# A macaron decoder layer on eight cores: tokens transposed on the host, two of 22 first-FFN units multiplied directly

## What was changed

The host also hands over x transposed and cut into the four blocks (`x_t`), which are loaded straight into place, so that TensorE turns no token of the first FFN. The blocks are multiplied by the gain (one value per partition) but not by the token's root mean square; units 0 and 1 are both multiplied directly in 512-column matmuls, unit 0 block by block as they land. The rows of x are still loaded, after the blocks, for the squares. The roots are spread over all partitions by two float32 matmuls with ones (`spread_rstd`), copied to `x_rstd`, and every gate result is multiplied by them on VectorE ahead of its Silu; the up results are not, and the factor is put in with the post norm's. The seven-product scheme starts with unit 2, and t1 to t4 are made of whole blocks.

```diff
+            every = slice(0, NK // 2)
+            sp.dma_start(gain_cols[:, :], a["ffn1_pre_g"]).then_inc(first_pieces, 16)
+            unit_half(0, 0, first_pieces)
+            x_block_load(0, slice(0, 2), x_block[0])
+            x_block_load(0, slice(2, 4), x_pair[1])
+            x_block_load(1, every, x_block[1])
+            unit_half(0, 1, unit_full[0])
+            for b in range(2, 4):
+                x_block_load(b, every, x_block[b])
+            unit_load(1)
+            sp.wait_ge(x_pair[1], 16)
+            for n in range(2):
+                x_pair_load(n)
+            unit_load(2)
+            for n in range(2, 4):
+                x_pair_load(n)
...
# ScalarE
+            def block_hi(b):
+                act.wait_ge(x_block[b], 16)
+                for k in range(NK // 2):
+                    act.activation(block_raw(b)[:, k, :], block_raw(b)[:, k, :], ACT.Copy, scale=block_gain(b, k))\
+                       .then_inc(norm0["x_scaled"], 1)
+                    act.wait_ge(norm0["x_scaled"], NK // 2 * (b - 1) + k + 1)
+                    act.activation(block_part(b, 0)[:, k, :], block_raw(b)[:, k, :], ACT.Copy).then_inc(norm0["hi"], 1)
...
+            first_left_hi(0, 0)
+            first_left_hi(0, 2)
+            b11_hi()
+            block_hi(1)
+            first_left_hi(0, 1)
+            first_left_hi(0, 3)
+            for b in range(2, 4):
+                block_hi(b)
             for b in range(4):
+                first_left_hi(1, b)
+            for t in range(4):
+                x_square(t)
...
# VectorE
+            first_left_lo(0, 0)
+            first_left_lo(0, 1)
+            b11_lo()
+            block_lo(1)
+            first_left_lo(0, 2)
+            first_left_lo(0, 3)
+            block_lo(2)
+            block_lo(3)
+            minus_t1_raw()
+            for n in range(4):
+                first_left_lo(1, n)
...
+                if p in HID_ORDER and not is_up:
+                    scale = x_rstd[:, t * HALF:(t + 1) * HALF]
+                    if p in QUARTER:
+                        dve.wait_ge(ffn[done], u - 1)
+                    dve.tensor_tensor(gate, gate if p in QUARTER else unit_bank(u, p), scale, ALU.mult)\
+                       .then_inc(ffn["scaled"], 1)
...
# GpSimd, behind the first FFN
+                after(pool, pool.tensor_scalar(left_half, left_half, right_half, x_ratio[:, t:t + 1], ALU.add, ALU.mult))
                 after(pool, pool.tensor_scalar(left_half, left_half, 1.0 / D, EPS, ALU.mult, ALU.add))
-                after(pool, pool.tensor_scalar(left_half, right_half, 1.0 / D, left_half, ALU.mult, ALU.add))
-                pool.tensor_tensor(rstd[:, t:t + 1], left_half, half_pow[:, 0:1], ALU.pow).then_inc(norm1["rstd_y"], 1)
+                after(pool, pool.tensor_tensor(left_half, left_half, half_pow[:, 0:1], ALU.pow))
+                pool.tensor_tensor(rstd[:, t:t + 1], left_half, rstd[:, NT + t:NT + t + 1], ALU.mult)\
+                    .then_inc(norm1["rstd_y"], 1)
...
# TensorE
-            for n in range(4):
-                turn_x(n)
-            first_unit(0)
-            turn_x(4)
-            turn_x(5)
-            first_unit(1)
-            turn_x(6)
-            turn_x(7)
-            first_unit(2)
-            first_unit(3)
...
+            def first_block(b):
+                h, t = divmod(b, 2)
+                pe.wait_ge(ffn["first_lo"], 2 * (h + 1))
+                for k in range(NK // 2):
+                    pe.wait_ge(norm0["lo"], NK // 2 * b + k + 1)
+                    for c in range(2):
+                        lh, ll = (first_left(0, 2 * c + h, part)[:, k * P:(k + 1) * P] for part in range(2))
+                        rh, rl = (block_part(b, part)[:, k, :] for part in range(2))
+                        mm = split3(pe, bank(FIRST_BANKS[c, t]), lh, ll, rh, rl, h == 0 and k == 0,
+                                    h == 1 and k == NK // 2 - 1, True)
                 mm.then_inc(ffn["first"], 1)
...
+            def spread_rstd(t):
+
+                pe.wait_ge(norm0["diagonals"], t + 1)
+                pe.matmul(bank(SPREAD_BANKS[t]), ones, diagonals, start=True, stop=True).then_inc(norm0["spread"], 1)
+
+            for b in range(4):
+                first_block(b)
+            second_part(0, 0)
+            second_part(1, 0)
+            spread_rstd(0)
+            second_part(0, 1)
+            pe.wait_ge(ffn["scaled"], 1)
+            spread_rstd(1)
+            pe.wait_ge(norm0["row"], 1)
+            second_part(1, 1)
```

More of the change, by code:

```diff
@@ L184, in build @@
         GATHER_START = (1, 2, 5)
-        products = [(1, 1)]
-        for u in range(1, UNITS):
+        products = [(2, 1)]
+        for u in range(2, UNITS):
             products += [(u, 2), (u, 6), (u, 5), (u, 7)] + [(u + 1, 1)] * (u + 1 < UNITS) + [(u, 4), (u, 3)]
@@ L222, in right, with block_raw, block_part, block_gain @@
             return rights[:, RIGHTS.index(name), part, :, :]
[L225 to L251, removed]
+        X_BLOCKS = ("b11", "b12", "b21", "b22")
+        FIRST_BANKS = {(0, 0): 3, (1, 0): 6, (0, 1): 5, (1, 1): 7}
+        SECOND_BANKS = {(0, 0): 4, (1, 0): 0, (0, 1): 1, (1, 1): 2}
+        FIRST_PARTS = [(c, t) for t in range(2) for c in range(2)]
+        SPREAD_BANKS = (2, 3)
+        def block_raw(b):
+            return (rights_raw[RIGHTS.index("t2")][:, 0], b12_raw, rights_raw[RIGHTS.index("t4")][:, 0], b22_raw)[b]
+        def block_part(b, part):
+            return right("t3" if b == 1 else X_BLOCKS[b], part)
+        def block_gain(b, k):
+            kk = b // 2 * (NK // 2) + k
+            return gain_cols[:, kk:kk + 1]
+        def t_raw(name):
+            return rights_raw[RIGHTS.index(name)][:, 1]
+        def first_left(u, b, part):
+            return left_ring[:, 4 * u + b, part, :]
         FIRST_HALF, LAST_HALF = range(NT // 2), range(NT // 2, NT)
@@ L400, in build @@
         MERGE_COL, Y_COL, H_COL = 2, 2 * NT, 2 * NT + 6
-        x_tile = [sem(f"x_tile{t}") for t in range(4)]
+        x_pair = [sem(f"x_pair{t}") for t in range(2)]
+        x_block = [sem(f"x_block{b}") for b in range(4)]
+        first_pieces = sem("first_pieces")
         resid_full = [sem(f"resid_full{u}") for u in range(2)]
         mem_full = sem("mem_full")
-        ffn = sems("ffn", "first_hi", "first_lo", "first", "left_hi", "left_lo", "sums", "product", "p1", "u2", "u3", "c11",
+        ffn = sems("ffn", "first_hi", "first_lo", "first", "scaled", "left_hi", "left_lo", "sums", "product", "p1", "u2", "u3", "c11",
                    "c22", "c12", "gate", "hid", "hid_sums", "stored", "raw", "down_sums", "rights_stored")
@@ L457, in _, with x_pair_load, x_block_load, unit_half @@
         def _(sp):
[L458 to L462, removed]
+            def x_pair_load(n):
+                if n >= 2:
+                    sp.wait_ge(norm0["sum_h"], 2 * (n - 1))
+                for t in (2 * n, 2 * n + 1):
+                    sp.dma_start(x_rows[:, t % 4, :], x_in[t * P:(t + 1) * P, :]).then_inc(x_pair[n % 2], 16)
+            def x_block_load(b, k, done):
+                h, t = divmod(b, 2)
+                sp.dma_start(block_raw(b)[:, k, :], a["x_t"][t][:, NK // 2 * h + k.start:NK // 2 * h + k.stop, :]).then_inc(done, 16)
+            def unit_half(u, i, done):
+                w = a[f"ffn1_w_{('gate', 'up')[u % 2]}"][0, u // 2]
+                k = slice(i * SLOT // 2, (i + 1) * SLOT // 2)
+                sp.dma_start(unit_raw[:, u % 2, k], w[:, k]).then_inc(done, 16)
             def unit_load(u):
-                if u == 2:
-                    sp.wait_ge(ffn["first"], len(FIRST_PARTS))
-                elif u > 2:
+                if u in (2, 3):
+                    sp.wait_ge(ffn["first_lo"], 4 * (u - 1))
+                elif u > 3:
                     sp.wait_ge(ffn["left_lo"], NUMBER[u - 2, 4] + 1)
-                    sp.wait_ge(ffn["sums"], 4 * (u - 2))
-                w = a[f"ffn1_w_{('gate', 'up')[u % 2]}"][0, u // 2]
+                    sp.wait_ge(ffn["sums"], 4 * (u - 3))
                 for i in range(2):
-                    k = slice(i * SLOT // 2, (i + 1) * SLOT // 2)
-                    sp.dma_start(unit_raw[:, u % 2, k], w[:, k]).then_inc(unit_full[u % 2], 16)
+                    unit_half(u, i, unit_full[u % 2])
             def raw_load(i):
@@ L647, in _, with row_scales @@
-            pool.wait_ge(norm0["t_lo"], 4 * (PAIRS - 1))
+            def row_scales(half):
+                col = slice(NT + 4 * half, NT + 4 * half + 4)
+                pool.wait_ge(norm0["sum_h"], 4 * half + 4)
+                after(pool, pool.tensor_scalar(sums[:, col], sums[:, col], 1.0 / D, EPS, ALU.mult, ALU.add))
+                pool.tensor_tensor(rstd[:, col], sums[:, col], half_pow[:, 0:4], ALU.pow).then_inc(norm0["rstd_h"], 1)
+            row_scales(0)
+            pool.wait_ge(norm0["x_scaled"], 3 * (NK // 2))
@@ L672, in down_sum @@
                 pool.tensor_tensor(dst, x, z, op).then_inc(ffn["down_sums"], 1)
```

(105 more changed lines are left out.)

349 lines of the change are left out of this document (127 added, 222 removed).

## The program it belongs to

```python
def rmsnorm(x, g):
    y = xf * lax.rsqrt(jnp.mean(xf * xf, axis=-1, keepdims=True) + EPS)
    return (y * g.astype(jnp.float32)).astype(x.dtype)

def swiglu(x, w_gate, w_up, w_down):
    return (jax.nn.silu(x @ w_gate) * (x @ w_up)) @ w_down

f = swiglu(rmsnorm(h, ffn1_pre_g[l]), ffn1_w_gate[l], ffn1_w_up[l], ffn1_w_down[l])
h = h + 0.5 * rmsnorm(f, ffn1_post_g[l])
...   # token mixing, cross-attention, a second FFN, a last norm
```

## Where the time went without the edit

| | |
|---|---|
| median of 3 runs | 1035.25 us (1018.09, 1035.25, 1160.56) |
| profiled execution, its own time | 1016.25 us |
| its span, slowest core (core 2) | 1014.5 us |
| granted TensorE clock, all cores | 0.992 to 0.997 |
| PE busy / PEld / DVE / ACT / POOL | 97% / 80% / 60% / 47% / 33% |
| PE busy in 0 to 10, 10 to 20, 20 to 30 us | 1.01, 6.84, 5.26 us |
| PE busy in 50 to 60, 60 to 70, 110 to 150 us | 10.00, 10.00, 40.00 us |
| moved by DMA in 10 to 20 us | 293 GB/s, share 0.99 |
| chain that ended last | PE 76%, DMA 11%, POOL 6%, DVE 3%, ACT 2% |

### Its profile

One profiled execution on the slowest core, in us unless ns is written; L12 is line 12 of the kernel. 1 busy time (PEld: TensorE's weight loads), 2 busy tenths in 40 slices (PEclk: granted clock), 3 DMA queues, 4 the chain that ended last, 5 costly groups with the idle time before them and its releaser, 6 DMA issues.

```text
span 1014.5 us, 12129 instructions; the slowest of 8 cores (1009.9 to 1014.5 us)
## 1 busy us (share of the span) xinstructions
PE 981.2 (97%) x4696; PEld 812.9 (80%) x4696; DVE 610.0 (60%) x559; ACT 477.0 (47%) x623; POOL 331.1 (33%) x284
## 2 busy tenths in 40 slices
PE   3999999999999999999999999999999999999996
PEld 2988788878888888878888888888877788877885
DVE  5895555655555455447463516776374478569885
ACT  6742332333333333344454315653463476468773
POOL 3787687687736426403000000542000002010000
PEclk9999999999999999999999999999999999999998
DMA  8236677676633233276995527432562189999940
GB/s 259 74 116 237 250 280 251 237 277 219 224 138 114 85 113 114 84 237 230 299 307 193 204 83 249 138 132 94 166 208 83 56 290 294 328 344 326 329 148 21
DMA packets 55017, 198.71 MB, mean 196 GB/s; under 512 B 5424, under 2 KB 5936, under 8 KB 45488
## 3 DMA queue, kind: packets, MB, share of 16 engines
q1 hardware_dynamic: 53376, 192.70, 55.8%
q10 hardware_dynamic: 1584, 5.24, 2.0%
HBM read 157.03 MB, written 40.89 MB: 195 GB/s over the span
## 4 chain that ended last, share of the span: by engine, by line
PE 76%; DMA 11%; POOL 6%; DVE 3%; ACT 2%; issue 1%; SPq 1%; ACTq 0%; POOLq 0%
PE ps L1596 23%; PE ps L1598 23%; PE ps L1597 23%; DMA down_steps<-down_raw 5%; DMA down_raw<-in_ffn_w_down 5%; POOL down_sums L672 4%; DMA unit_raw<-in_ffn_w_gate 2%; PE ps L1840 1%; PE ps L1859 1%; PE ps L1851 1%; PE ps L1726 1%; SPq L486 1%; POOL block_sums L625 1%; POOL rights L632 0%; DVE ring_def_r L1169 0%
## 5 line engine op out<-in xcount | busy, mean ns | idle before, releaser
L1596 PE MATMUL ps<-rights,left_ring 128*128 128x512 f32 (+1 forms) x636 | 243.6, 383 | 3.6 <-ACT sum L869 1.7
L1597 PE MATMUL ps<-rights,left_ring 128*128 128x512 f32 (+1 forms) x636 | 242.8, 382 | 0.0
L1598 PE MATMUL ps<-rights,left_ring 128*128 128x512 f32 (+1 forms) x636 | 242.8, 382 | 0.0
L1596 PEld LDWEIGHTS ps<-rights,left_ring 128*128 128x128 f32 x636 | 119.9, 189 | 28.7 <-DVE left_ring L1235 2.6
L1598 PEld LDWEIGHTS ps<-rights,left_ring 128*128 128x128 f32 x636 | 119.8, 188 | 22.8
L1597 PEld LDWEIGHTS ps<-rights,left_ring 128*128 128x128 f32 x636 | 119.8, 188 | 22.7
L1235 DVE TENSOR_TENSOR left_ring<-block_sums,left_ring 128x512 fp32r<-128x512 f32 x84 | 84.2, 1010 | 48.8 <-ACT left_ring L822 48.6
L1235 DVE TENSOR_TENSOR left_ring<-unit_raw,left_ring 128x512 fp32r<-128x512 f32 x63 | 66.8, 1062 | 58.1 <-ACT left_ring L822 58.1
L822 ACT ACTIVATE left_ring<-unit_raw 128x512 fp32r<-128x512 f32 x63 | 39.0, 630 | 120.1 <-PE ps L1598 48.6
L625 POOL TENSOR_TENSOR block_sums<-unit_raw 128x512 f32<-128x512 f32 x42 | 61.8, 1472 | 55.4 <-DVE left_ring L1235 51.8
L822 ACT ACTIVATE left_ring<-block_sums 128x512 fp32r<-128x512 f32 x84 | 52.5, 626 | 38.3 <-PE ps L1598 33.6
(11 more groups left out here) (418 smaller groups left out, 2265.5 us busy)
## 6 DMA issues: line engine op xcount, KB each, us to landing
ring_def<-down_steps SPq DMA_DIRECT2D x25, 512.0 KB, 7.0
unit_raw<-in_ffn_w_gate SPq DMA_DIRECT2D x22, 512.0 KB, 7.3
unit_raw<-in_ffn_w_up SPq DMA_DIRECT2D x22, 512.0 KB, 6.6
down_raw<-in_ffn_w_down SPq DMA_DIRECT2D x11, 1024.0 KB, 6.6
down_steps<-down_sums SPq DMA_DIRECT2D x11, 1024.0 KB, 5.7
down_steps<-hid_sums SPq DMA_DIRECT2D x11, 768.0 KB, 5.1
ring_def<-in_ffn_w_gate_up SPq DMA_DIRECT2D x7, 1024.0 KB, 12.0
ring_gh<-down_steps SPq DMA_DIRECT2D x12, 512.0 KB, 7.2
```

The source lines that it names most:

```text
L1596: pe.matmul(dst, lh, rh, start=first, stop=False, skip_group_check=read_on_the_way)
L1597: pe.matmul(dst, lh, rl, start=False, stop=False, skip_group_check=read_on_the_way)
L1598: return pe.matmul(dst, ll, rh, start=False, stop=last, skip_group_check=read_on_the_way)
```

## On the chip

New time over old: 0.9891, so faster.

The changed kernel takes 1006.14 us (median of 4 runs, 1005.57 to 1006.47), 0.9891 of the kernel before, 95% interval [0.9874, 0.9908]: 11 us less than 1017.

The account below looks back on a forecast made before the run. TensorE was taken to bound the kernel nearly everywhere except the start. Unit 1 done near 58 us instead of 73.8 gains 16 us; less 2 given back, 14 from 1017 gives 1003 us, 8 in 10 between 996 and 1013.

Parts of the forecast that it names:

- the first product at 8.7 us: Kernel start: half megabytes land near 5.0 and 7 us, then two copies and two subtractions at 0.55 and 0.69 us.
- Waits and the slow start, 3.8 to 4.8 us in the sum: Units 0 and 1: 1.8 us for a slow start as before, plus 2 to 3 us for waits.
- The 192 matmuls of 0.227 us: Units 0 and 1 after the change: 43.5 us on TensorE, 1.5 us more than before, since unit 1 is direct.
- The reason given for that wait: Second half of the roots: needs 4 MB of rows landing behind 7 MB of other loads, about when TensorE asks.
- The 2 us given back for later stages: Taken off the 16 us gained by the end of unit 1, leaving 14 us.
- Three reasons: For the 2 us: 40 more VectorE multiplications, mostly in idle time; late rows for roots; one more post-norm step per tile.
- The strongest way to the other side: Scaling ahead of Silu and doubled token loads delay 20 units by 1 us each, unit 2's hand-over by 10; no chance given.

## Afterwards

### Why the prediction missed its size, step by step

The main cause of the measured 11 us is the start. Before, TensorE's first real product came at 22.6 to 24.8 us, behind loads, norms and transposes of token tiles; with tokens that come transposed it comes at 9.7 to 13.6 us, 12.0 us earlier in the mean of eight cores, and the first FFN's units end 10.6 us earlier (456.2 and 445.6 us). That a later start costs was tried: with 1 MB of other weights loaded ahead, the first product came 2.9 us later, the units ended 2.6 us later, and the ratio to the kernel before rose from 0.9891 to 0.9926 (3.6 us). An earlier one still, by 1.6 us with the gain's load second, brought 0.4 us by the end of the units and no time: there TensorE waits for VectorE.

**The step that failed: the first product at 8.7 us.** The prediction had TensorE's first product 16 us earlier than before and, with 2 us given back later, 14 us gained from 1017 (1003 us); it was 11.8 us in the mean and 13.56 on the slowest core. The sum was: the first half megabyte there at 5.0 us, the second near 7, and 1.7 us of copies and subtractions. The last term was right (1.65 us on core 0, 1.7 in the mean). The landings were the miss: ScalarE had the first half megabyte at 5.2 to 8.5 us (mean 7.0) and the second at 8.1 to 11.9 (mean 10.1), 3.1 us later than the sum had it.

For the first landing the prediction took that of one token tile before, which was a contiguous tile, issued first. A 4 KB load of the gain now stands ahead, in 128 pieces of 32 bytes; with it second in the queue the first landing came at 5.5 us in the mean instead of 7.0 (6.6 to 7.1 in seven other runs with the gain first). The time stayed as it was, since the lead was lost in the waits below. For the second landing the trace of before had a warning: on its core 2 the load behind the first tile, the gain's broadcast, was there at 7.56 us and the second tile only at 9.38.

```profile
7.56 1.28 DVE L1199 SCALAR_TENSOR_TENSOR normed<-x_rows,rstd,gain_pre 128x1024 f32<-128x1024 f32 x1 [7.56 <-DMA gain_pre<-in_ffn_pre_g]
...
9.38 1.06 ACT L749 ACTIVATE square_out<-x_rows 128x1024 bf16<-128x1024 f32 x1 [3.21 <-DMA x_rows<-in_x]
```

In the changed kernel the second landing came 3.1 us behind the first in the mean, with the gain first or second; why, wasn't isolated.

**Waits and the slow start, 3.8 to 4.8 us in the sum: too small on the slowest cores.** Units 0 and 1 were to take 49.3 us from the first product; they took 51.0 us on core 2 and 51.7 on core 0. The 192 matmuls of 0.227 us were right. On core 2 the slow start cost 2.3 us instead of 1.8 (eleven matmuls some 0.43 us apart), the two spreading matmuls 2.1 us instead of 1.8, and the waits 3.0 us, at the upper end of the 2 to 3 given: 2.1 ahead of the second spreading matmul (the matmul that spreads the second half of the tokens' roots over all partitions), 2.0 to 2.1 on every core, and 0.9 ahead of unit 2 (0.74 idle, and the restart), for VectorE's first result of unit 1. What the prediction had not counted is what follows a wait: on five cores (0, 1, 4, 5 and 7) the granted clock fell to 0.5 for 3.4 us behind it, at 0.427 us a matmul, which costs 1.7 us.

**The reason given for that wait was wrong in the main.** The prediction named the late rows of x. The rows were there (the last landed at 43.6 to 46.1 us). The second half's roots were late all the same, at 54.1 us on core 0, because ScalarE took the last two squares only behind TensorE's first spreading matmul. Even so VectorE's four small multiplications by them (of a 128-column unit matrix, one for each token tile), begun at 54.26, could have been done by 55.2 us, when TensorE came to wait. They took 2.9 us instead of 0.9 on all eight cores: two of them took 1.3 us each beside two of GpSimd's 512-column weight sums (1.33 and 1.32 us on core 0). That is the 2.0 to 2.1 us, by the trace; no run removed these two alone. In the first group one such multiplication took 4.5 us, against a median of 0.28: it started 0.16 us behind GpSimd's 2048-column subtraction and ended with it, and TensorE stood up to 1.3 us ahead of the first spreading matmul. Moving the subtraction moved the block with it: onto the second group, with TensorE's wait there up from 2.1 to 5.1 us and the ratio to the kernel before at 0.9922. With the subtraction and the weight sums behind both groups and the squares taken earlier, no multiplication took over 0.3 us and the wait was zero on all eight cores. The Trainium skill, page "SBUF — State Buffer", section "SBUF: two separate sides", has this as a rule: the port pair that VectorE and GpSimd share "is an **exclusive lock**, not a bandwidth split", held for the whole instruction by whichever starts first. The traces agree: blocked until GpSimd's operation ends, 4.5 us behind one of 4.6 and 1.3 us behind one of 1.33, not slowed in proportion.

**Moving the wait is not removing it.** With only the second spreading matmul behind unit 1, TensorE waited 3.1 us ahead of unit 2 instead, for unit 1's first result from VectorE, and the time was 1006.8 us (ratio 0.9909). With that result also taken ahead of a low part that no product needed for another 16 us, half pace vanished on all cores and the kernel took 1004.8 us; its ratio of 0.9886 [0.9872, 0.9901] can't be told from the changed kernel's 0.9891 [0.9874, 0.9908].

**The 2 us given back for later stages: they cost less than nothing.** Three reasons were given. The extra multiplications on VectorE cost nothing as far as they were tried: with 30 of 40 cut to one column VectorE was busy 36 us less and the kernel took 1005.6 us. The late roots are the wait within unit 1 told above. Behind the first FFN's units, where the post norm has its longer chain on GpSimd, 0.8 us were lost in the mean (556.2 to 557.0 us); whether that chain is why wasn't tried. Against this the seven-product units were faster, by 2.7 us on core 2 and 1.3 in the mean. Before, TensorE stood there three times on core 2 for ScalarE's copy of a sum (0.39, 0.37 and 0.95 us, with the restarts behind them 2.4 us), once behind a weight load that ScalarE had waited 7.9 us for; the changed kernel's profiled execution has none of these on any core. That is not a sure gain of the change, since the same waits came back on two cores, 3.1 and 3.5 us, in the run with the subtraction and the weight sums held back.

**The strongest way to the other side** (waits of 1 us in each unit and 10 at the hand-over, 1033 us) didn't come: TensorE's waits from the first product to the hand-over came to 2.3 to 4.6 us a core, and in the units behind it the only one left was 0.8 us near 440 us, which the kernel before has as well.

So the direction held and the start was rightly named as what the change gains by; its size was off. On core 2, the slowest before: the start gave 11.7 us instead of 16.0, units 0 and 1 cost 1.9 us more than before instead of 0.2, and what lies behind gave 1.9 us instead of costing 2: 11.6 us gained instead of 14. That the total came out nearer than the start is luck in part: some 6 us were missed in the start and units 0 and 1, and some 4 came back from later stages for a reason that the prediction didn't have.

### What to carry to other kernels

Take the landing of a first load from a core's worst row, with all cores starting at once, and count what is queued ahead of it, even 4 KB. Before a long GpSimd operation is put beside VectorE, look at which small VectorE operation starts just behind it and who waits for that one: 0.28 us can become 4.5, and even 512 columns on GpSimd can make it 1.3. And take a wait away only with what is behind it in view: here it moved twice, from the first group of small multiplications to the second, and from the spreading matmul to unit 2.

### What the runs showed of the hardware that was not expected

- GpSimd and VectorE block each other both ways. GpSimd's subtraction of 2048 columns took 4.6 us when it started first and 7.68 us when VectorE's two-input operations had started just ahead of it (it ended 4.5 us behind the last of them); its power of 4 columns took 3.08 us beside a VectorE operation of 2.3 us and 1.02 us otherwise.
- In the changed kernel TensorE's wait of 2.0 to 2.1 us was followed by 3.4 us at a granted clock of 0.5 on five of eight cores, and had no such sequel on the other three; one of 3.1 us was on six, one of 5.1 us on eight, and, with the squares first, one of 1.8 to 3.1 us on four. Waits of up to 1.3 us in unit 1 were followed by none.
- The granted clock in the changed kernel's profile reads 1.00 for 13 to 17 us of core 0, although matmuls start 0.427 us apart there, against 0.227 later: at the start of a trace the pace has to be read from the starts.
